# Turning the gated result in the middle of TensorE's step, in a kernel of two banded-attention mixers

**Trace summary.** The page is one execution under the profiler, slowest core; times in us unless marked ns, Lnnn a source line. Parts: engine busy times, 40 slices in busy tenths (PEclk is TensorE's granted clock), DMA queues, the critical chain, the costliest instruction groups (busy, mean ns, idle before and its releaser), DMA issues. The chain is left out here.

```text
span 3414.5 us, 57689 instructions
## 1 busy us (share of the span) xinstructions
PE 3312.4 (97%) x18405; PEld 2922.4 (86%) x18405; DVE 2154.1 (63%) x4449; ACT 1738.1 (51%) x4102; POOL 1401.6 (41%) x1778
## 2 busy tenths in 40 slices
PE   8999999999999999999999989999999889999999
PEld 7999788999999997788999878888787778888787
DVE  7567673555777776547887676665347776665335
ACT  3678216668777772325666553333335643333333
POOL 6465544555666765313333434443002234443000
PEclk9999999999999999999999999999999899999999
DMA  8211772111212126300000322222464122222464
GB/s 305 69 32 46 279 262 102 45 37 54 64 55 69 57 64 235 140 1 26 0 0 18 118 75 86 80 86 86 136 218 158 50 74 86 80 86 86 137 202 160
DMA packets 111990, 338.32 MB, mean 99 GB/s; under 512 B 11794, under 2 KB 40386, under 8 KB 102979
## 3 DMA queue, kind: packets, MB, share of 16 engines
q1 hardware_dynamic: 111810, 336.12, 28.4%
HBM read 274.18 MB, written 61.10 MB: 98 GB/s over the span
## 5 line engine op out<-in xcount | busy, mean ns | idle before, releaser
L2145 PE MATMUL ps<-down_high,hidden_high 128*128 128x512 f32 x688 | 269.2, 391 | 7.4 <-DVE hidden_low L2012 4.5
L2147 PE MATMUL ps<-down_high,hidden_low 128*128 128x512 f32 x688 | 268.0, 390 | 0.0
L2146 PE MATMUL ps<-down_low,hidden_high 128*128 128x512 f32 x688 | 268.0, 389 | 0.0
L2010 DVE TENSOR_TENSOR down_low<-down_raw,down_high 128x1024 fp32r<-128x1024 f32 x86 | 108.7, 1264 | 247.7 <-ACT down_high L1923 247.3
L2081 PE MATMUL ps<-columns_combined,up_high_even 128*128 128x512 f32 (+1 forms) x648 | 248.2, 383 | 12.5 <-DVE columns_combined L4191 2.7
L2082 PE MATMUL ps<-columns_combined,up_high_even 128*128 128x512 f32 (+1 forms) x648 | 246.9, 381 | 0.0
L2083 PE MATMUL ps<-columns_combined,up_low_even 128*128 128x512 f32 (+1 forms) x648 | 246.8, 381 | 0.0
L2081 PE MATMUL ps<-columns_combined,up_high_odd 128*128 128x512 f32 x616 | 239.9, 389 | 4.6 <-DVE gates L2018 4.6
L2083 PE MATMUL ps<-columns_combined,up_low_odd 128*128 128x512 f32 x616 | 239.7, 389 | 0.0
L2082 PE MATMUL ps<-columns_combined,up_high_odd 128*128 128x512 f32 x616 | 239.7, 389 | 0.0
L1923 ACT ACTIVATE down_high<-down_raw 128x1024 fp32r<-128x1024 f32 x86 | 91.2, 1060 | 284.3 <-PE ps L2147 271.7
(11 more groups left out here) (469 smaller groups left out, 10107.9 us busy)
## 6 DMA issues: line engine op xcount, KB each, us to landing
mod_weights<-in_w_mod SPq DMA_DIRECT2D x48, 1024.0 KB, 6.5
up_raw<-in_w_up SPq DMA_DIRECT2D x44, 1024.0 KB, 4.9
down_raw<-in_w_down SPq DMA_DIRECT2D x88, 512.0 KB, 3.6
hidden_columns<-hidden SPq DMA_DIRECT2D x44, 512.0 KB, 2.6
hidden_columns<-hidden_columns SPq DMA_DIRECT2D x88, 256.0 KB, 3.9
w_unit_raw<-in_w_in_b SPq DMA_DIRECT2D x22, 768.0 KB, 4.4
x_kept<-x SPq DMA_DIRECT2D x24, 512.0 KB, 3.1
group_rows<-unit_rows SPq DMA_DIRECT2D x64, 132.0 KB, 1.8
```

The costliest lines, as they stand in the source:

```text
L2145: nc.tensor.matmul(out, h_hi[to][:, t], down_hi[to][:, cols], start=begin, stop=False)
L2146: nc.tensor.matmul(out, h_hi[to][:, t], down_lo[to][:, cols], start=False, stop=False)
L2147: last = nc.tensor.matmul(out, h_lo[to][:, t], down_hi[to][:, cols], start=False, stop=(end and to == self.slot(h, f, s)))
```

**Old kernel.**

| what | value |
|---|---|
| time, median of 3 runs | 3415.88 us (3415.35 to 3422.26) |
| the profiled execution: its own time | 3416.32 us |
| its span in the profile | 3414.5 us |
| TensorE busy | 3312.4 us (97%) |
| VectorE busy | 2154.1 us (63%) |
| ScalarE busy | 1738.1 us (51%) |
| POOL busy | 1401.6 us (41%) |

**Computes.**

```
def mixer_a(h, w_in, ...):
    q, k, v, gate = split(h @ w_in)
    q, k = rope(rmsnorm(q)), rope(rmsnorm(k))
    o = banded_attention(q, k, v, 127, sink)
    return o * silu(gate)

def mixer_b(h, w_in, ...):
    for g, (window, dilation) in enumerate(B_PAIRS):
        outs[g], lses[g] = dilated_group(q, k, v, window, dilation)
    wts = softmax(lses, over the groups)
    return sum(wts * outs) * silu(gate)
```

**Change tried.** TensorE's transposes of `fold` move from the end of its step to the middle: behind the projection's first half, ahead of the turning of the probabilities. Their waits move with them unchanged. ScalarE's copy of the turned result moves from behind the copy of the projection to ahead of it. VectorE, POOL and the DMA queues keep their order.

```diff
@@ -1028,6 +1028,18 @@
                     p = at("project")
                     if p:
                         project_part(p, t, range(0, KT // 2))
+                    a = at("fold")
+                    if a and a.g.final:
+                        pe.wait_ge(core.gated.sem, core.gated.at(a.i - FINAL + 1))
+                        pe.wait_ge(core.turned_used.sem, core.turned_used.at(a.i - FINAL + 1))
+
+                        newest = a.i + LAG["fold"] - LAG["turn"]
+                        newest = min(newest, ITEMS - 1) if isinstance(newest, int) else newest
+                        with_keys = not SHARED or newest // TILES % 2 == 0
+                        pe.wait_ge(core.kq_out_dve.sem, core.kq_out_dve.at(made(3, newest) + with_keys))
+                        for x in range(2):
+                            last = nc.tensor.transpose(y_bank[:, x], U[:, a.q, 0, x * P:(x + 1) * P], core.ident[:])
+                        last.then_inc(core.turned.sem, 1)
                     a = at("turn_probs")
                     if a:
                         pe.wait_ge(core.probs.sem, core.probs.at(4 * a.i + 4))
@@ -1054,18 +1066,6 @@
                         last.then_inc(core.pv.sem, 1)
-                    a = at("fold")
...
-                        last.then_inc(core.turned.sem, 1)
                 walk(pe, step)
 
             @block.scalar
@@ -1126,6 +1126,10 @@
+                    a = at("fold")
+                    if a and a.g.final:
+                        act.wait_ge(core.turned.sem, core.turned.at(a.i - FINAL + 1))
+                        act.activation(a.g.columns(columns, a.unit - a.g.first, a.t), y_bank, ACT.Copy).then_inc(core.turned_used.sem, 1)
                     a = at("project")
                     if a:
                         act.wait_ge(core.acc.sem, core.acc.at(a.i + 1))
@@ -1134,10 +1138,6 @@
-                    a = at("fold")
-                    if a and a.g.final:
-                        act.wait_ge(core.turned.sem, core.turned.at(a.i - FINAL + 1))
-                        act.activation(a.g.columns(columns, a.unit - a.g.first, a.t), y_bank, ACT.Copy).then_inc(core.turned_used.sem, 1)
```

**After the run.** Change in run time: +0.74%.

The kernel got slower: 3444.4 us, the median of 4 executions, against 3416.6 for the kernel before; the ratio is 1.0074, with a 95% interval of 1.0062 to 1.0085. The profiled execution took 3445.0 us, its span 3443.2, which is 28.7 more than before.

| stretch | before | after | difference |
|---|---|---|---|
| up to the first step with a fold | 140.7 | 139.2 | -1.5 |
| first mixer, 25 steps | 181.1 | 191.3 | +10.2 |
| first mixer, drain | 27.3 | 34.0 | +6.7 |
| between, and the second mixer's first groups | 730.0 | 730.3 | +0.3 |
| second mixer, first step with a fold | 6.9 | 9.0 | +2.1 |

The account below looks back on a forecast made before the run. TensorE bounds the first mixer; a 7.29 us VectorE-POOL ring bounds the second's last group. Terms 5.1 + 1.3 + 4.8 + 2.5 + 0 + 6.5 = 20.2 on 3416.3, less 0.4, gave 3436 us; range 3424 to 3448.

Parts of the forecast that it names:

- rival 3: Second mixer's last group: TensorE becomes late in the ring, some 25 steps grow by 0.5 us each, 3448 us; chance 0.09.
- (d): First mixer's drain: "out" waits for the whole chain and the fold, 1.0 us more per item; 2.5 us, bounds 1 and 4.
- (a): First mixer, six narrow (256-column) steps with a key: TensorE waits 0.85 us each for VectorE's key; 5.1 us.
- (b): First mixer, five wide (384-column) steps with a key: TensorE waits 0.25 us each for the key; 1.3 us.
- (c): First mixer, ten narrow steps without a key: POOL's gated rows come late, five pairs at 0.95 us; 4.8 us.
- (e): Second mixer's last group, steps with projection: TensorE's wait is absorbed and the step stays 7.29 us; cost 0.
- The ring: Second mixer's last group: VectorE and POOL wait for each other in turn, which sets every step at 7.29 us.
- (f): Second mixer's drain: probabilities' turning and "out" stand behind the wait for the gate; 6.5 us, bounds 3 and 9.
- the entry's wait: Second mixer's first step with a fold: TensorE waits 1.9 us once for the gate, then runs that much later.
- Rival 1: POOL gets ahead after one wait per unit, (c) vanishes, half of the drains' cost is hidden: 11 us, 3427; chance 0.15.
- Rival 2: Not slower: in the second mixer TensorE finds all inputs ready and line 1027's 4.2 us go, 3412 us; chance 0.05.
- rival 4: First mixer: the clock falls in 24 narrow and keyed steps, some 1.7 us each, 3475 us; chance 0.03.

**Why the prediction was right, and where its sizes were off.**

The direction came out as forecast, and so did the mechanism in the steps: TensorE waits at the new place for the key and the gate, and the second mixer's step stays. The time lies in the range, but 8 us above the value and at the very edge of the 3429 to 3444 that I gave this forecast by itself; the room above was left for rival 3, which did not come. Of the 8 us, 4 are the term that failed, (d); some 3 lie in stages that the change leaves alone (last point), and I take those as chance. Term by term:

- (a) and (b), the key's wait: 6.4 forecast. The six narrow steps grew by 0.87 or 0.88 each (5.2), the wide ones with a key by 1.4 in all, of which 0.6 fall in the very first step with a fold, which the forecast did not count. The run with the other bank shows that this wait is the cause. The rows of waits show 4.1 for the key and 2.2 for the gate, where I had forecast about 6 and some 5: in the step shown TensorE's matmuls stood 0.62 idle, its weight loads 0.80. That the wait of the earlier trace rows agrees with a rule of the chip says little: the program itself asks for that wait, and no run here lets both use bank 4 at once.
- (c), the gate in narrow steps without a key: 4.8 forecast, 3.3 measured over the ten steps. The alternation is there: after the change these steps are 6.90, 7.14, 6.47, 6.67, 7.58 long, where they were 6.86, 6.79, 6.42, 5.97, 6.86. It was mis-sized by 1.5. Leaving out the longer line 1204 was right: after the change it takes 0.16 us in all six narrow steps with a key, where it took 0.66 in two of them before.
- (d), the first mixer's drain: 2.5 forecast, 6.7 measured, outside my bounds of 1 and 4. This is the term that failed: it was mis-sized, and it left the clock out. The order costs 4.5 at most against my 2.5, and the halved clock, for which the sum had nothing in this drain and the rivals only a half-sentence, makes at least 2.2. It is in part luck of the executions too, as the kernel before kept its full clock in its profiled execution.
- (e), the second mixer's steps: 0 forecast, -0.1 measured. The ring holds the step, shown by moving POOL's weighing alone. The 0.8 us that I left between the score and VectorE was enough: VectorE still waits some 0.6 a step for POOL. The wait at the new place is smaller than the 0.3 a step that I expected, 2.6 us in 24 steps.
- (f), the second mixer's drain: 6.5 forecast, 8.2 with the 2.1 of the entry. I took the entry's wait to be spent against the ring for good; in the drain TensorE comes to the front and that lateness is paid, as the run with the old order in the drains also shows, which still ends this group 1.8 later (there with the longer entry). The clock is not what differs here: it was 0.64 over this drain before and 0.62 after.
- What was not in the sum: 4.8 in stages that nothing was changed in, less 1.5 at the start. The granted clock over those stages fell from 0.989 to 0.985. There the profiled executions of all versions spread from 2123.2 to 2128.0, the longer ones mostly with more time at half clock; that of the kernel before is the shortest, and the run that only weighs first, with the fold where it was, has 2127.1. So I take it as chance; that was not tried by itself.

Rival 1 (POOL catches up) did not come: 3.3 of (c) are left, and that every second step no longer waits is what (c) itself reckons with. Rival 2 failed at the place where it was to be decided: in the second mixer's group and in narrow steps without a key the fold started as the gate ended (1202.44 and 305.83 in the timelines). Rival 3 did not come, and of rival 4 nothing in the steps, where the granted clock stayed at 1.00; the clock fell in the drain alone. The 1.7 us a step at which I had priced it stood on no row.

**What to carry to other kernels.**

A wait of the busiest engine may be only where its slack is spent: here 4.2 us vanished from one line and none of it from the time, since two other engines handed each other the step. Before a consumer is moved forward, look up when its inputs are ready against the new place, in every loop that shares the code, and look at the drain by itself, where overlap between neighbouring items is all that there is. Look for the ring that sets the step and shorten it; here that was one block moved on POOL.

**What the runs showed of the hardware.**

84 transposes added to a stretch made it 2.2 us shorter, since they kept TensorE's granted clock at 1.00 instead of 0.87; twice as many made it 5.6 longer. The same drain with the same order took 27.3 us at a granted clock of 1.00 and 31.0 at 0.83, in two executions.
